# A third of the expert weights' low parts goes from VectorE to GpSimd, in a two-layer attention, Mamba and mixture-of-experts kernel

## The chip, the cores and the metric

The kernel runs on one core of a Trainium2 chip. The metric is the device time of one execution in microseconds (us). A core has TensorE for matmuls (PE in the profile, with PEld for its weight loads), VectorE (DVE), ScalarE (ACT), GpSimd (POOL), and SyncE (SP), which here only issues transfers.

## The reference

Two trunk layers are computed for 384 tokens (128 of a prompt, 256 of a sample) of width 1024: layer 0 mixes with two kinds of attention, layer 1 with a bidirectional Mamba-2 scan. After each mixer comes a grouped mixture of experts, which the change is mostly about:

```python
hp = modulate(xp, norm2_g[l], mp[3], mp[4])
scores = jax.nn.sigmoid((t @ router_w).astype(jnp.float32))
best = jnp.argmax(grp_score, axis=-1)          # one of 4 groups for each token
_, idx = lax.top_k(jnp.where(in_group, sel, -jnp.inf), TOP_K)   # 2 of its 4 experts
hid = swiglu(jnp.einsum('td,edf->tef', t, w_in))
routed = jnp.einsum('tef,efd->td', hid * gates[..., None], w_out)
shared = swiglu(t @ sh_in) @ sh_out
xp = xp + mp[5] * (routed + shared)
```

Everything is float32. Where a matmul has to be exact enough for the router, each factor is split into a rounded high part and the rest.

## The kernel before

**Split products.** A weight tile w is taken apart into `whi` (w rounded to the fp32r type, by ScalarE) and `wlo` (w minus `whi`, a `tensor_tensor` subtract of two tiles in SBUF). `mm3` (lines 1947 to 1949) then issues three fast matmuls: high by high, high by low, low by high. For the weights of the projections (the stream of `raw` tiles) GpSimd makes `wlo` (`low_step`, line 688, four instructions of 128x512 for each tile). For the experts' weights VectorE makes it (`low_e`, line 1688).

**The expert loop.** Tokens are sorted by group into blocks of 128 rows. With these inputs layer 0 has five blocks and layer 1 has four. Each engine runs a loop over the blocks. A block takes the weights of the four experts of its group, as 24 units of 128x1024 floats (0.52 MB each, `EXPERT_ORDER`). SP loads a unit into one of 12 `raw`/`raw_more` slots (line 617), ScalarE rounds it into one of 6 `whi` slots (`split_e`, line 1060), VectorE makes the low part in the matching `wlo` slot, and TensorE uses it in 6 matmuls of 512 columns. Semaphores say how far each has come: `e_in`, `e_hi`, `e_lo` and `e_used`. The slot of `raw` is free once the low part is made (SP waits for `e_lo`); the slots of `whi` and `wlo` are free once TensorE is through (ScalarE waits for `e_used`).

Between the units VectorE has other work in a fixed order (`one_block` in its `moe`): `hidden` (line 1694, gate times SiLU times the second half, reading a bank of PSUM), `turned_lo` (line 1700, the low part of the turned hidden rows, from a bank) and `blk_part` (line 1680, the low part of the next block's tokens, from two banks). The order by units of a block is 6, 7, 8, hidden 0, 9 to 12, hidden 1, 13, turned_lo 0, 14 to 16, hidden 2, 17 to 19, turned_lo 1, 20 to 22, hidden 3, turned_lo 2, 23, then unit 0 of the next block, turned_lo 3, blk_part, and units 1 to 5 of the next block.

**Ahead of the loop** VectorE makes the first six units' low parts, adds the shared expert's result to `x` (`residual`, line 1553, eight jobs `shd`), and makes the first block's low part. **After the loop** ScalarE stores the last block (`y_sb`), GpSimd gathers the tokens' rows by index (line 724), TensorE turns them (line 2323, jobs `comb`), and VectorE adds them to `x`. In layer 0 the squares of `x` for the next norm are made by ScalarE (line 857) behind these, and TensorE sums all eight by matmuls with ones (`norm_part`, line 1993), put between the last three `comb` jobs. The other norms that follow a projection (`residuals`) have VectorE add squares 1 to 6 onto the first (`add_square`, line 1334), and TensorE sums two tiles only. While the tokens' rows arrive after layer 0's loop, GpSimd makes the low parts of the first three weight tiles of layer 1.

**Filling.** Rows of `y_dram` that no block writes must hold finite numbers. GpSimd fills each layer's with 1.5 MB of `x` (`fill_results`, line 741): layer 0's after the low part of the tile `ak01`, layer 1's after that of `zw7`.

Of the kernel before, what the change touches and what calls it, by code (L numbers as in the profile page):

```python
# [23 lines left out]
F32 = mybir.dt.float32  # L24
F32R = mybir.dt.float32r
ALU = mybir.AluOpType
# [254 lines left out]
def build(nc, inp, out):  # L281
    ctx = ExitStack()
    with ctx:
# [149 lines left out]
        def sq_slot(phase, kc):  # L433
            return kc if kc < SQS else kc - SQS + phase % 2

        def sq_base(phase):
            return sum(KC - 1 - p % 2 for p in range(phase))

# [36 lines left out]
        class LoopSems:  # L475


            def __init__(self, layer):
                def own(name):
                    return sem(f"{name}_{layer}")  # L480

                self.e_in = [own(f"e_in{i}") for i in range(RAW_SLOTS)]
                self.e_lo = own("e_lo")
# [75 lines left out]
        def raw_unit(j):  # L559

            slot = j % RAW_SLOTS
            return unit(raw if slot < SLOTS else raw_more, slot)

        def bk(job):
            return bank[BANK_OF[job][0]]
# [11 lines left out]
        def _(sp):  # L577
# [12 lines left out]
            def moe(layer):  # L590
# [10 lines left out]
                sp.wait_ge(lo_done, SPLIT_NO["sow7" if layer else "wo3"] + 1)  # L601
                sp.sem_inc(ls.e_lo, RAW_SLOTS)
                count = block_count(sp)
                with sp.Fori(0, count) as it:
                    grp = sp.value_load(blk_grp[0:1, bass.ds(it, 1)], min_val=0, max_val=NGRP - 1)
                    for j in range(GRP_UNITS):
# [7 lines left out]
                        if j == SLOTS:  # L614
                            finished(sp, JOB[f"shd{layer}_{KC - 1}"])
                        sp.wait_ge(ls.e_lo, it * GRP_UNITS + (j + 1))
                        sp.dma_start(raw_unit(j), inp["experts"][grp * GRP_UNITS + (layer * NGRP * GRP_UNITS + j)]
                                     ).then_inc(ls.e_in[j % RAW_SLOTS], 16)
                sp.wait_ge(ls.e_lo, count * GRP_UNITS + RAW_SLOTS)

# [60 lines left out]
        def _(pool):  # L681
# [16 lines left out]
            def moe(layer):  # L698
# [3 lines left out]
                pool.wait_ge(place_ready, 2 * layer + 2)  # L702
                pool.wait_ge(rows_out, 48 + 64 * layer)
# [3 lines left out]
                pool.wait_ge(rows_out, 96 + 64 * layer)  # L707
                pool.dma_start(slot_row[:, :, :], row_dram[layer].rearrange("(b p) c -> p b c", p=P)).then_inc(rows_in, 16)
# [9 lines left out]
                pool.wait_ge(groups_ready, layer + 1)  # L718
                count = block_count(pool)
                pool.wait_ge(ls.y_out, count * 16 + 16)  # L720
                pool.sem_inc(pool_step, 1)  # L721
# [16 lines left out]

            def fill_results(layer):

                pool.dma_start(y_dram[layer][MIN_BLOCKS * P:, :].rearrange("(p r) f -> p (r f)", p=P),
                               x[:, :, :].rearrange("p k n -> p (k n)")).then_inc(rows_out, 16)

            low_to("ak01")
            pool.wait_ge(x_in, 16)
            fill_results(0)
            low_to("va_hi")

# [7 lines left out]
            low_to("zw7")  # L756
            taken(pool, JOB[f"comb0_{KC - 1}"])
            fill_results(1)

# [530 lines left out]
        def _(dve):  # L1290
# [370 lines left out]
            def moe(layer):  # L1661
# [23 lines left out]
                def low_e(it, j):  # L1685

                    dve.wait_ge(ls.e_hi, it * GRP_UNITS + (j + 1))
                    dve.tensor_tensor(unit(wlo, j), raw_unit(j), unit(whi, j).bitcast(F32),  # L1688
                                      ALU.subtract).then_inc(ls.e_lo, 1)

# [45 lines left out]
                last = last_block(dve)  # L1736
                for j in range(4):
                    low_e(0, j)
                for kc in range(3):
                    residual(JOB[f"shd{layer}_{kc}"], layer, 5, kc)  # L1740
                low_e(0, 4)
                for kc in range(3, 5):
                    residual(JOB[f"shd{layer}_{kc}"], layer, 5, kc)
                blk_part(0, FIRST_PERM)
                for kc in range(5, KC):
                    residual(JOB[f"shd{layer}_{kc}"], layer, 5, kc)
                low_e(0, 5)
                dve.wait_ge(rows_in, 16 * (layer + 1))
                with dve.Fori(0, last) as it:
                    one_block(it, False)  # L1750
                one_block(last, True)
                for kc in range(KC):
                    residual(JOB[f"comb{layer}_{kc}"], layer, 5, kc)

            dve.wait_ge(mod_ready, 2)
            taken(dve, JOB["turn0"])
            dve.wait_ge(rows_out, 48)
            residuals("wo", 0, 2, 1)
# [164 lines left out]
            for g in range(SSD_G):  # L1923
# [5 lines left out]
                if g + 1 < SSD_G:  # L1929
                    add_group_squares(g + 1)  # L1930
            dve.wait_ge(rows_out, 112)
            residuals("so", 1, 2, 3)
# [4 lines left out]
        def _(pe):  # L1937
# [48 lines left out]

            def norm_part(phase, k0, k1):

                n = JOB[f"norm{phase}"]
                dst = (opened(n) if k0 == 0 else bk(n))[:, 0:NTOK]  # L1990
                for kc in range(k0, k1):
                    pe.wait_ge(sq_ready, KC * phase + kc + 1)
                    ins = pe.matmul(dst, k("ones"), squares[phase][:, kc % SQS, :], start=kc == 0, stop=kc == KC - 1)  # L1993
                    ins.then_inc(sq_used if kc < KC - 1 else jobs_done, 1)
# [37 lines left out]
            for m_ in range(MOD_PIECES):  # L2032
                mod_piece((0, 0, m_))
                if m_ == 3:

                    norm_part(0, 0, KC)
            turn_mod(0, 0)
# [147 lines left out]
            def moe(layer):  # L2185
# [76 lines left out]
                with pe.Fori(0, count) as it:  # L2262
                    def e_split_in(j):
                        pe.wait_ge(ls.e_lo, it * GRP_UNITS + (j + 1 + RAW_SLOTS))

# [52 lines left out]
                for kc in range(KC):  # L2318
                    if layer < DEPTH - 1 and kc >= 5:
                        norm_part(phase + 1, 0 if kc == 5 else kc - 3, kc - 2)  # L2320
                    dst = opened(JOB[f"comb{layer}_{kc}"])
                    for t in range(TILES):
                        ins = pe.transpose(dst[:, t * P:(t + 1) * P], y_tok[:, t * D + kc * P:t * D + (kc + 1) * P],
                                           k("ident"))
                    ins.then_inc(jobs_done, 1)
# [3 lines left out]

            norm_part(2, 5, KC)  # L2330
            n = JOB["dt"]
# [353 lines left out]
```

## Time and profile before

| | before |
|---|---|
| median of 3 runs (lowest to highest) | 1229.04 us (1226.12 to 1231.22) |
| the profiled execution's own time | 1229.04 us |
| its span, first to last instruction | 1226.5 us |
| TensorE busy | 1056.9 us, 86% of the span |
| VectorE, ScalarE, GpSimd busy | 671.6, 644.6, 341.8 us |
| expert loop of layer 0, TensorE's first to last matmul | 391.7 to 568.3 us |
| expert loop of layer 1 | 1062.9 to 1204.8 us |

Busy times of TensorE come from pipelined matmuls with modelled ends: a matmul of 512 columns is shown with 0.39 us, while the next one starts 0.23 us after it. "PEclk" and "granted clock" are TensorE's clock in parts of full speed. A wait is put down to what came last.

### The profile page before, as it was taken

The numbers are of one execution on the slowest core, as the hardware profiler recorded it, in microseconds if no ns is written. First come the engines' busy times: TensorE is split into PE (matmuls) and PEld (weight loads), VectorE is DVE, ScalarE is ACT, GpSimd is POOL, SyncE is SP. The second block draws the span as 40 slices with busy tenths as digits, with TensorE's granted clock in tenths as the row PEclk, the third lists the DMA queues.
The fourth block names the chain that finished last, engine by engine and source line by source line (L and its number), as shares of the span: only waits on it lengthen the run. The fifth ranks groups of instructions, "written<-read, shape, count | busy, mean of one in ns | idle before, by whom it ended". The sixth has DMA issues, their size and how long they took to land.

```text
span 1226.5 us, 16657 instructions
## 1 busy us (share of the span) xinstructions
PE 1056.9 (86%) x5654; PEld 828.6 (68%) x5654; DVE 671.6 (55%) x1097; ACT 644.6 (53%) x1150; POOL 341.8 (28%) x291
## 2 busy tenths in 40 slices
PE   5599996896989999995879999777767899999994
PEld 1386752445945888884579999766656785678883
DVE  0342636435254999993566630176655024599992
ACT  2523532335253888885455543577765224388881
POOL 0340702005103000002236565365545620200000
PEclk9799998997999999998889999988988898999997
DMA  8743519990038999994313333555630402799983
GB/s 317 306 150 125 195 66 380 417 387 35 1 157 273 409 411 411 410 396 171 112 69 106 131 111 137 179 140 173 174 111 1 172 1 77 289 409 411 411 324 120
DMA packets 86685, 265.98 MB, mean 217 GB/s; under 512 B 7584, under 2 KB 40160, under 8 KB 73568
## 3 DMA queue, kind: packets, MB, share of 16 engines
q1 hardware_dynamic: 78496, 243.30, 52.4%
q0 software_dynamic: 3200, 12.66, 3.1%
q10 hardware_dynamic: 4928, 9.23, 2.0%
q8 instruction: 36, 0.59, 0.2%
q14 instruction: 25, 0.20, 0.1%
HBM read 244.92 MB, written 15.51 MB: 212 GB/s over the span
## 4 chain that ended last, share of the span: by engine, by line
PE 69%; ACT 8%; DVE 7%; issue 7%; DMA 5%; POOL 4%; ACTq 0%; DVEq 0%; SPq 0%; POOLq 0%
PE bank L1947 15%; PE bank L1948 15%; PE bank L1949 15%; POOL wlo L688 4%; PE bank L1971 3%; PE bank L2451 3%; PE bank L2216 2%; PE bank L2028 2%; ACT seg L1247 2%; DMA raw<-stream 2%; ACT whi L816 2%; PE bank L2191 1%; PE bank L2410 1%; ACT hn L866 1%; PE bank L1993 1%
## 5 line engine op out<-in xcount | busy, mean ns | idle before, releaser
L688 POOL TENSOR_TENSOR wlo<-raw,whi 128x512 fp32r<-128x512 f32 x168 | 222.9, 1358 | 307.6 <-ACT whi L816 307.6
L1947 PE MATMUL bank<-hhi,whi 128*128 128x384 f32 (+1 forms) x504 | 175.2, 348 | 19.2 <-POOL wlo L688 8.9
L1948 PE MATMUL bank<-hlo,whi 128*128 128x384 f32 (+1 forms) x504 | 172.1, 341 | 0.0
L1949 PE MATMUL bank<-hhi,wlo 128*128 128x384 f32 (+1 forms) x504 | 171.8, 341 | 0.0
L1688 DVE TENSOR_TENSOR wlo<-raw_more,whi 128x1024 fp32r<-128x1024 f32 x108 | 128.9, 1221 | 25.3 <-ACT whi L1060 23.1
L1060 ACT CAST whi<-raw_more 128x1024 fp32r<-128x1024 f32 x108 | 111.3, 1050 | 40.4 <-DMA raw_more<-experts 23.1
L1688 DVE TENSOR_TENSOR wlo<-raw,whi 128x1024 fp32r<-128x1024 f32 x108 | 127.4, 1218 | 4.0 <-ACT whi L1060 3.3
L1060 ACT CAST whi<-raw 128x1024 fp32r<-128x1024 f32 x108 | 111.7, 1052 | 19.7 <-DMA raw<-experts 10.0
L1947 PE MATMUL bank<-whi,blk_hi 128*128 128x512 f32 x288 | 114.0, 396 | 3.7 <-DVE wlo L1688 2.0
L1947 PEld LDWEIGHTS bank<-hhi,whi 128*128 128x128 f32 (+1 forms) x504 | 96.1, 191 | 31.1 <-POOL wlo L688 13.0
L1949 PE MATMUL bank<-whi,blk_lo 128*128 128x512 f32 x288 | 113.6, 395 | 0.0
L1948 PE MATMUL bank<-wlo,blk_hi 128*128 128x512 f32 x288 | 113.6, 395 | 0.0
L816 ACT CAST whi<-raw 128x2048 fp32r<-128x2048 f32 x42 | 79.4, 1901 | 64.3 <-PE bank L1949 40.0
L724 POOL DMA_INDIRECT y_tok<-y_rows,slot_of x6 | 5.6, 940 | 334.6 <-POOLq L721 333.4
L1949 PEld LDWEIGHTS bank<-hhi,wlo 128*128 128x128 f32 (+1 forms) x504 | 96.3, 191 | 0.5
L1948 PEld LDWEIGHTS bank<-hlo,whi 128*128 128x128 f32 (+1 forms) x504 | 96.5, 191 | 0.0
L1553 DVE SCALAR_TENSOR_TENSOR x<-bank,mod,x 128x128 f32<-128x128 f32 x96 | 33.6, 408 | 87.6 <-PE bank L1949 49.8
L1947 PEld LDWEIGHTS bank<-whi,blk_hi 128*128 128x128 f32 x288 | 54.4, 189 | 16.9 <-DVE wlo L1688 2.6
L1948 PEld LDWEIGHTS bank<-wlo,blk_hi 128*128 128x128 f32 x288 | 54.6, 189 | 11.8
L1949 PEld LDWEIGHTS bank<-whi,blk_lo 128*128 128x128 f32 x288 | 54.5, 189 | 11.6
L2451 PE MATMUL bank<-seg,xtok 128*64 128x128 f32 x384 | 34.5, 302 | 31.4 <-issue 22.7
L1947 PE MATMUL bank<-whi,ht_hi 128*128 128x512 f32 x144 | 59.2, 411 | 1.1 <-DVE ht_lo L1700 1.1
(344 smaller groups left out, 2018.2 us busy)
## 6 DMA issues: line engine op xcount, KB each, us to landing
raw<-stream SPq DMA_DIRECT2D x61, 1024.0 KB, 4.8
raw<-experts SPq DMA_DIRECT2D x108, 512.0 KB, 11.6
raw_more<-experts SPq DMA_DIRECT2D x108, 512.0 KB, 11.1
modw<-core_mods SPq DMA_DIRECT2D x32, 1024.0 KB, 8.7
rowb<-acs_rows SPq DMA_DIRECT2D x48, 256.0 KB, 5.0
shared<-shared SPq DMA_DIRECT2D x6, 1024.0 KB, 7.9
h_next<-h_blk SPq DMA_DIRECT2D x9, 512.0 KB, 10.1
y_rows<-y_sb ACTq DMA_DIRECT2D x9, 512.0 KB, 6.6
```

The lines of the kernel that those rows point to most:

```text
L688: ins = pool.tensor_tensor(wlo[:, q % SPL, w], raw[:, pos % RAW, w], whi[:, q % SPL, w].bitcast(F32), ALU.subtract)
L816: act.copy(whi[:, q % SPL, :], raw[:, pos % RAW, :]).then_inc(hi_done, 1)
L1060: act.copy(unit(whi, j), raw_unit(j)).then_inc(ls.e_hi, 1)
L1247: ins = act.activation(part, part, ACT.Exp, bias=bias3[:, t, h:h + 1], scale=1.0)
L1553: ins = dve.scalar_tensor_tensor(x[:, kc, a:e], bk(job)[:, a:e], modcol(layer, section, kc, cls), x[:, kc, a:e], ALU.mult, ALU.add)
L1688: dve.tensor_tensor(unit(wlo, j), raw_unit(j), unit(whi, j).bitcast(F32), ALU.subtract).then_inc(ls.e_lo, 1)
L1947: pe.matmul(dst, whi_, xhi_, start=first, stop=False)
L1948: pe.matmul(dst, whi_, xlo_, start=False, stop=False)
L1949: return pe.matmul(dst, wlo_, xhi_, start=False, stop=last)
L1971: ins = pe.matmul(bank[MOD_BANK][32 * grp:32 * grp + 32, :], silc[:, m_, :], w[:, grp * 512:(grp + 1) * 512], start=m_ == 0, stop=m_ == KC ...
L2028: ins = pe.matmul(dst, lhs, rhs, start=i == 0, stop=i == len(parts) - 1)
L2451: ins = pe.matmul(dst[64 * p_:64 * p_ + 64, c * P:(c + 1) * P], lhs, rhs, start=False, stop=j >= len(terms) - 2, skip_group_check=True)
```

## The change

Five edits. (1) In the expert loops GpSimd makes the low part of every third unit (`by_pool`: units 2, 5, 8, ... 23 of a block), each in one instruction of 128x1024; VectorE keeps the other 16 of 24. `e_lo` becomes two semaphores, and SP and TensorE wait for the one that belongs to the unit (`low_count`). (2) Ahead of the loop VectorE makes four units' low parts and not six, in another order among the residuals. (3) After layer 0's loop the `comb` jobs take the form of the other norms: VectorE adds squares 1 to 6, TensorE sums two tiles. `norm_part` stays only for the first norm. (4) Both layers' fills are issued together, after the low part of `aq01`. (5) The slots of the squares' tiles and the semaphore counts follow from this.

```diff
             return unit(raw if slot < SLOTS else raw_more, slot)
 
+        def by_pool(j):
+
+            return j % 3 == 2
+
+        def low_count(ls, it, j, ahead=0):
+
+            if by_pool(j):
+                return ls.e_lo_pool, it * (GRP_UNITS // 3) + (j // 3 + 1 + ahead // 3)
+            return ls.e_lo_dve, it * (GRP_UNITS - GRP_UNITS // 3) + (j - (j + 1) // 3 + 1 + ahead - ahead // 3)
+
...
-                        sp.wait_ge(ls.e_lo, it * GRP_UNITS + (j + 1))
+                        sp.wait_ge(*low_count(ls, it, j))
...
                 pool.wait_ge(groups_ready, layer + 1)
                 count = block_count(pool)
+                with pool.Fori(0, count) as it:
+                    for j in range(GRP_UNITS):
+                        if by_pool(j):
+                            pool.wait_ge(ls.e_hi, it * GRP_UNITS + (j + 1))
+                            pool.tensor_tensor(unit(wlo, j), raw_unit(j), unit(whi, j).bitcast(F32),
+                                               ALU.subtract).then_inc(ls.e_lo_pool, 1)
                 pool.wait_ge(ls.y_out, count * 16 + 16)
...
-            def fill_results(layer):
-
+            low_to("aq01")
+            pool.wait_ge(x_in, 16)
+            for layer in range(DEPTH):
                 pool.dma_start(y_dram[layer][MIN_BLOCKS * P:, :].rearrange("(p r) f -> p (r f)", p=P),
                                x[:, :, :].rearrange("p k n -> p (k n)")).then_inc(rows_out, 16)
-
-            low_to("ak01")
-            pool.wait_ge(x_in, 16)
-            fill_results(0)
             low_to("va_hi")
...
             low_to("zw7")
-            taken(pool, JOB[f"comb0_{KC - 1}"])
-            fill_results(1)
...
-                    dve.wait_ge(ls.e_hi, it * GRP_UNITS + (j + 1))
-                    dve.tensor_tensor(unit(wlo, j), raw_unit(j), unit(whi, j).bitcast(F32),
-                                      ALU.subtract).then_inc(ls.e_lo, 1)
+                    if not by_pool(j):
+                        dve.wait_ge(ls.e_hi, it * GRP_UNITS + (j + 1))
+                        dve.tensor_tensor(unit(wlo, j), raw_unit(j), unit(whi, j).bitcast(F32),
+                                          ALU.subtract).then_inc(ls.e_lo_dve, 1)
...
-                for j in range(4):
+                for j, kcs in ((0, ()), (1, (0, 1)), (3, (2, 3)), (4, (4,))):
                     low_e(0, j)
-                for kc in range(3):
-                    residual(JOB[f"shd{layer}_{kc}"], layer, 5, kc)
-                low_e(0, 4)
-                for kc in range(3, 5):
-                    residual(JOB[f"shd{layer}_{kc}"], layer, 5, kc)
+                    for kc in kcs:
+                        residual(JOB[f"shd{layer}_{kc}"], layer, 5, kc)
                 blk_part(0, FIRST_PERM)
                 for kc in range(5, KC):
                     residual(JOB[f"shd{layer}_{kc}"], layer, 5, kc)
-                low_e(0, 5)
...
-                for kc in range(KC):
-                    residual(JOB[f"comb{layer}_{kc}"], layer, 5, kc)
+                if layer == DEPTH - 1:
+                    for kc in range(KC):
+                        residual(JOB[f"comb{layer}_{kc}"], layer, 5, kc)
+                else:
+                    residuals(f"comb{layer}_", layer, 5, phase + 1)
...
-                    if layer < DEPTH - 1 and kc >= 5:
-                        norm_part(phase + 1, 0 if kc == 5 else kc - 3, kc - 2)
                     dst = opened(JOB[f"comb{layer}_{kc}"])
...
-            norm_part(2, 5, KC)
+            added_squares_sum(2)
+            last_square_sum(2)
```

## Rows read from the trace of the kernel before

**Rows 1.** Busy time by stretch, blocks of both loops (start:end; PE, PEld, DVE, ACT, POOL).

```profile
427.00:462.00 35.00, 35.00 (x162) 28.68 (x161) 32.12 (x36) 28.73 (x36) 0.00 (x0) 1.00 1.03 411
1098.00:1133.00 35.00, 35.00 (x162) 28.68 (x161) 32.33 (x37) 28.68 (x37) 0.00 (x0) 1.00 1.03 411
```

**Rows 2.** TensorE's waits inside the two loops (us in total, times, longest).

```profile
PE bank L1947 <- DVE wlo L1688: 2.0, 1, 2.0
...
PE bank L1947 <- DVE x L1553: 1.8, 1, 1.8
PE bank L1947 <- DVE ht_lo L1700: 1.1, 1, 1.1
```

**Rows 3.** VectorE's groups in the loop, all blocks (x count | busy us, mean ns | idle before).

```profile
L1694 DVE SCALAR_TENSOR_TENSOR hid_e<-bank,gate_now,sg_e 128x256 f32<-128x256 f32 x36 | 17.2, 477 | 0.0
L1700 DVE TENSOR_TENSOR ht_lo<-bank,ht_hi 128x256 fp32r<-128x256 f32 x36 | 15.0, 417 | 1.6 <-ACT ht_hi L1071 1.6
L1680 DVE TENSOR_TENSOR blk_lo<-bank,blk_hi 128x512 fp32r<-128x512 f32 x22 | 14.1, 683 | 6.7 <-ACT blk_hi L1053 6.7
```

**Rows 4.** The timeline at the ends of the loops (start us, us, engine).

```profile
378.28 4.63 DVE L1688 TENSOR_TENSOR wlo<-raw,whi 128x1024 fp32r<-128x1024 f32 x4 [0.39 <-issue]
...
391.74 0.50 PE L1947 MATMUL bank<-whi,blk_hi 128*128 128x512 f32 x1 [1.97 <-DVE wlo L1688]
...
397.26 3.78 DVE L1688 TENSOR_TENSOR wlo<-raw_more,whi 128x1024 fp32r<-128x1024 f32 x3 [5.50 <-ACT whi L1060]
...
567.86 0.40 PE L1949 MATMUL bank<-whi,ht_lo 128*128 128x512 f32 x1
...
1069.43 3.83 DVE L1688 TENSOR_TENSOR wlo<-raw_more,whi 128x1024 fp32r<-128x1024 f32 x3 [6.34 <-ACT whi L1060]
...
1204.42 0.40 PE L1949 MATMUL bank<-whi,ht_lo 128*128 128x512 f32 x1
```

**Rows 5.** GpSimd's subtracts: durations in ns, shortest, median, longest.

```profile
L688 POOL TENSOR_TENSOR wlo<-raw,whi x168: 1252/1297/1749, 38.0 to 989.2; 128x512 fp32r<-128x512 f32 x168
...
L800 POOL TENSOR_TENSOR ylo<-xf,yhi x16: 987/1311/1460, 924.4 to 951.0; 128x384 fp32r<-128x384 f32 x16
```

**Rows 6.** VectorE and GpSimd at work together: timeline, and VectorE's durations by line.

```profile
285.88 16.90 POOL L688 TENSOR_TENSOR wlo<-raw,whi 128x512 fp32r<-128x512 f32 x12 [91.99 <-ACT whi L816]
...
296.24 5.41 DVE L1489 TENSOR_TENSOR hlo<-o_sb,hhi 128x384 fp32r<-128x384 f32 x4 [1.98 <-ACT hhi L1022]
...
L1489 DVE TENSOR_TENSOR hlo<-o_sb,hhi x8: 550/1528/1620, 283.4 to 300.0; 128x384 fp32r<-128x384 f32 x8
...
L1903 DVE TENSOR_TENSOR seg<-seg,bank x48: 678/681/689, 797.3 to 911.2; 128x512 f32<-128x512 f32 x48
...
L1346 DVE TENSOR_TENSOR hn<-x,rstd x32: 546/551/558, 29.3 to 1015.4; 128x384 f32<-128x384 f32 x32
```

**Rows 7.** After layer 0's loop: timeline, and add_square's durations elsewhere.

```profile
577.00 14.76 POOL L688 TENSOR_TENSOR wlo<-raw,whi 128x512 fp32r<-128x512 f32 x12
...
582.53 3.34 DVE L1553 SCALAR_TENSOR_TENSOR x<-bank,mod,x 128x128 f32<-128x128 f32 x10 [17.43 <-PE bank L2323]
...
592.62 0.58 ACT L844 ACTIVATE rstd<-bank,kon 128x384 f32<-128x384 f32 x1 [1.00 <-PE bank L1993]
...
L1334 DVE TENSOR_TENSOR sq<-sq x6: 545/548/1436, 317.6 to 338.4; 128x384 f32<-128x384 f32 x6
L1334 DVE TENSOR_TENSOR xsq<-xsq x6: 545/650/1006, 987.3 to 1008.7; 128x384 f32<-128x384 f32 x6
```

**Rows 8.** Where the fills will stand: GpSimd's timeline, the chain, TensorE's wait.

```profile
59.91 11.46 POOL L688 TENSOR_TENSOR wlo<-raw,whi 128x512 fp32r<-128x512 f32 x8 [9.90 <-ACT whi L816]
84.09 5.27 POOL L688 TENSOR_TENSOR wlo<-raw,whi 128x512 fp32r<-128x512 f32 x4 [12.72 <-ACT whi L816]
...
77.40 4.68 DMA raw<-stream
...
PE bank L1947 <- POOL wlo L688: 0.4, 1, 0.4
```

**Rows 9.** DMA issues while layer 1's fill runs today (KB each, us to landing).

```profile
y_rows<-x POOLq DMA_DIRECT2D x1, 1536.0 KB, 10.1
...
raw<-stream SPq DMA_DIRECT2D x1, 1024.0 KB, 7.3
```

More of the change, by code:

```diff
@@ L433, in sq_slot @@
         def sq_slot(phase, kc):
-            return kc if kc < SQS else kc - SQS + phase % 2
+            return kc if kc < SQS else kc - SQS + (phase > 0)
         def sq_base(phase):
-            return sum(KC - 1 - p % 2 for p in range(phase))
+            return (KC - 1 + (KC - 2) * (phase - 1)) if phase else 0
         bank = [ctx.enter_context(nc.psum_tensor(f"bank{i}", [P, 512], F32)) for i in range(8)]
@@ L482, in __init__ @@
                 self.e_in = [own(f"e_in{i}") for i in range(RAW_SLOTS)]
-                self.e_lo = own("e_lo")
+                self.e_lo_dve, self.e_lo_pool = own("e_lo_dve"), own("e_lo_pool")
                 self.e_used = own("e_used")
@@ L601, in moe @@
                 sp.wait_ge(lo_done, SPLIT_NO["sow7" if layer else "wo3"] + 1)
-                sp.sem_inc(ls.e_lo, RAW_SLOTS)
+                sp.sem_inc(ls.e_lo_dve, RAW_SLOTS - RAW_SLOTS // 3)
+                sp.sem_inc(ls.e_lo_pool, RAW_SLOTS // 3)
                 count = block_count(sp)
@@ L615, in moe @@
                             finished(sp, JOB[f"shd{layer}_{KC - 1}"])
-                        sp.wait_ge(ls.e_lo, it * GRP_UNITS + (j + 1))
+                        sp.wait_ge(*low_count(ls, it, j))
                         sp.dma_start(raw_unit(j), inp["experts"][grp * GRP_UNITS + (layer * NGRP * GRP_UNITS + j)]
                                      ).then_inc(ls.e_in[j % RAW_SLOTS], 16)
-                sp.wait_ge(ls.e_lo, count * GRP_UNITS + RAW_SLOTS)
+                for j in (GRP_UNITS - 2, GRP_UNITS - 1):
+                    sp.wait_ge(*low_count(ls, count - 1, j, RAW_SLOTS))
             for pos in range(AT["wo0"]):
@@ L702, in moe @@
                 pool.wait_ge(place_ready, 2 * layer + 2)
-                pool.wait_ge(rows_out, 48 + 64 * layer)
+                pool.wait_ge(rows_out, 32 * DEPTH + 16 * TILES * layer)
                 for t in range(TILES):
@@ L706, in moe @@
                                             tok_row[:, t, :], None).then_inc(rows_out, 16)
-                pool.wait_ge(rows_out, 96 + 64 * layer)
+                pool.wait_ge(rows_out, 32 * DEPTH + 16 * TILES * (layer + 1))
                 pool.dma_start(slot_row[:, :, :], row_dram[layer].rearrange("(b p) c -> p b c", p=P)).then_inc(rows_in, 16)
@@ L1751, in moe @@
                 one_block(last, True)
-                for kc in range(KC):
-                    residual(JOB[f"comb{layer}_{kc}"], layer, 5, kc)
+                if layer == DEPTH - 1:
[3 more added lines that the diff above has]
+                    residuals(f"comb{layer}_", layer, 5, phase + 1)
             dve.wait_ge(mod_ready, 2)
             taken(dve, JOB["turn0"])
-            dve.wait_ge(rows_out, 48)
+            dve.wait_ge(rows_out, 32 * DEPTH)
             residuals("wo", 0, 2, 1)
@@ L1930, in _ @@
                     add_group_squares(g + 1)
-            dve.wait_ge(rows_out, 112)
             residuals("so", 1, 2, 3)
@@ L1985, in turn_mod, with first_norm_sum @@
                 ins.then_inc(jobs_done if in_core else mod_turned, 1)
[L1987 to L1993, printed above, removed]
+            def first_norm_sum():
+                n = JOB["norm0"]
+                dst = opened(n)[:, 0:NTOK]
+                for kc in range(KC):
+                    pe.wait_ge(sq_ready, kc + 1)
+                    ins = pe.matmul(dst, k("ones"), squares[0][:, kc % SQS, :], start=kc == 0, stop=kc == KC - 1)
                     ins.then_inc(sq_used if kc < KC - 1 else jobs_done, 1)
@@ L2034, in _ @@
                 if m_ == 3:
-                    norm_part(0, 0, KC)
+                    first_norm_sum()
             turn_mod(0, 0)
@@ L2263, in e_split_in @@
                     def e_split_in(j):
-                        pe.wait_ge(ls.e_lo, it * GRP_UNITS + (j + 1 + RAW_SLOTS))
+                        pe.wait_ge(*low_count(ls, it, j, RAW_SLOTS))
                     def up(i):
```

## The prediction

> **What bounds the kernel now.** I read the busy time by stretch first, then TensorE's waits inside the expert loops, then the timeline at their ends. The stretches show whole blocks in which TensorE is busy from end to end, VectorE for 32 of 35 us, and GpSimd not at all; the DMA engines are full too, at 411 GB/s [rows 1]. The waits say whether VectorE, though so busy, is ever late: in both loops together TensorE waits 4.9 us, 3.8 of it before the first matmul of a loop [rows 2]. So TensorE sets the pace: five blocks from 391.74 to 568.3 are 35.3 us each, four from 1062.9 to 1204.8 are 35.5 [rows 4]. Taking work off VectorE there can win next to nothing. The question is what GpSimd's help costs.
>
> **Edit 1, the loop.** VectorE loses 8 of 24 subtracts a block; four back to back take 4.63 us, 1.157 each [rows 4], so 9.3 us of its work go and 16 x 1.157 = 18.5 us stay. GpSimd gains 8 of 128x1024, a size that no row shows. Its 128x512 takes 1.25 us alone and its 128x384 0.99 [rows 5]. By that slope 1024 columns take 1.252 + 4 x 0.265 = 2.31 us, by twice the 512 they take 2.50. The median of the 512s is 1.297, above their shortest, so I lean to the upper end and take 2.45: 19.6 us a block. Each engine alone would fit into 35.3 us.
>
> They don't work alone. Where both subtract tiles in SBUF, VectorE's 128x384 goes from 0.55 us to a median of 1.53, while GpSimd's twelve take 16.90 us instead of 12 x 1.252 = 15.0 [rows 5, 6]. The same VectorE operation with one factor in a PSUM bank stays at 0.68 (678 to 689 ns, 48 times), though GpSimd's work lies beside it [rows 6]. `low_e` has both factors in SBUF; `hidden`, `turned_lo` and `blk_part` read a bank. The pair of a GpSimd 512 and a VectorE 384 takes 5.41 / 4 = 1.35 us. Alone they are 1.25 and 0.48 (starting four back to back), together 1.73. So they nearly take turns, and only 0.38 us per GpSimd instruction overlaps [rows 5, 6].
>
> For a block in turns: 19.6 + 18.5 - 8 x 0.38 = 35.1 us, already TensorE's pace. To that comes what VectorE does in between: 4 x 0.48 hidden, 4 x 0.42 turned_lo, 2 x 0.68 blk_part = 4.9 us, and its waits for the turned rows, (6.7 + 1.6)/9 = 0.9 [rows 3]. Six of these operations (2.7 us) follow a pair of VectorE's units and so lie beside GpSimd's turn; hidden 1, turned_lo 3, blk_part and the waits, 3.2 us, stand between two VectorE units, with one GpSimd unit (2.45 - 0.38 = 2.1 us) beside them. 1.1 us stay open: 36.2 us for a block, if no turn is lost by a unit that isn't rounded yet.
>
> A second way: while GpSimd is busy VectorE runs at 0.48/1.35 = 0.355 of its speed. GpSimd is busy 8 x 2.45 x 16.90/15.0 = 22 us. If all of that meets subtracts, they take 18.5 + 0.645 x 22 = 32.7, and the block 32.7 + 4.9 + 0.9 = 38.5; if 5.8 us of it meet the other work and the waits, 18.5 + 0.645 x 16.2 + 5.8 = 34.8. The middle is 36.6. I take 36.6, since the first way allows for no lost turn, and 34.8 and 38.5 as its ends.
>
> What a block time T costs: the low part of unit 6 of the first block is ready at about 398.5 in layer 0 (the start at 397.26 and one duration) and 1070.6 in layer 1; 113 and 89 more units follow, and 1.4 us of matmuls after the last. Today that gives (568.3 - 1.4 - 398.5)/113 = 1.490 us a unit and (1204.8 - 1.4 - 1070.6)/89 = 1.492 [rows 4], or 35.8 a block. Below that T costs nothing: six slots between ScalarE and TensorE take up the unevenness. Above it each microsecond costs 202/24 = 8.4 us in both loops. 36.6 costs 8.4 x 0.8 = +6.7 us; the ends are 0 and 8.4 x 2.7 = +23.
>
> Who is late: TensorE at `e_split_in`, at units in no fixed place, then ScalarE behind it, whose `whi` slots come free later. SP's loads wait for GpSimd's units in order, so later loads stand behind them; as the DMA engines are full today [rows 1], this queue only gets shorter. 0.
>
> *From the Trainium skill.* Behind the row of 1.35 us stands the page "SBUF — State Buffer", section "Who interferes with whom": a VectorE instruction with two SBUF inputs and a GpSimd one that reads SBUF exclude each other, for the whole instruction. The trace agrees that they exclude each other, not that it is for the whole traced duration. What that would give is the second rival.
>
> **Edit 2, the start of the loops.** VectorE drops two subtracts, one of them ahead of the last residual. But TensorE's `shd` jobs, behind the first block's gathered rows, release the last residual. I take -0.2 us; at most the two start waits would go, -3.8 [rows 2]. GpSimd starts units 2 and 5 only after its six gathers, at about 389.5, and ends at about 395; TensorE, at 1.4 us or more a unit from 391, needs unit 2 at 394 and unit 5 at 398. Hidden; a late gather would make it +1.
>
> **Edit 3, the norm after layer 0's loop.** The chain is residual (0.65 a chunk: ten instructions in 3.34 us), add, last square, sum. GpSimd makes twelve low parts from 577.0 to 591.8 beside it [rows 7], and `add_square` has both factors in SBUF. Its own rows show 0.55 alone and up to 1.0 and 1.44 beside GpSimd [rows 7]. Two residuals end at 583.8; six pairs of residual and add follow, alone 1.13 each (then the reciprocal root starts at 583.8 + 6.8 + 0.8 = 591.4), all at the longest 2.09 to GpSimd's end (about 595.4). Against 592.62 that is -1.2 to +2.8; with pairs of 1.45, near GpSimd's own turn of 1.41, it is 593.3: +0.7.
>
> **Edit 4, the fills.** GpSimd is idle from 71.4 to 84.1, so issuing costs nothing [rows 8]. But 3.1 MB leave from 71.4 on, a fill takes 10.1 us, and the load on the longest chain is issued at 77.40: 4.68 us, then rounding, low part, and TensorE, which waits 0.4 us for it already [rows 8, 9]. Beside one fill a load of the same size takes 7.3 [rows 9]. So +2.6, from 0 (fills through by then) to +5.2 (twice that, for two). Where the fills were, nothing waits for them: 0. **Edit 5** moves no instruction.
>
> **Sum.** 6.7 - 0.2 + 0.7 + 2.6 = +9.8 us on the profiled execution's 1229.04, which is also the median of the runs: 1239.
>
> **Rivals.**
> - *Hidden.* The turns fit under TensorE's pace (T at or below 35.8, for instance if a GpSimd unit takes 2.31: 36.2 - 8 x 0.14 = 35.1). For it: six slots, and VectorE's idle time before a unit's rounding is done falls beside GpSimd's turn. Then 0 + 3.1: 1232, with ends 1228 and 1235. Chance 0.29.
> - *Full exclusion.* No overlap: 19.6 + 18.5 + 1.1 = 39.2 us a block, 8.4 x 3.4 = +29, with the 3.1 of the other edits 1261. Against it: the pair of 1.35. For it: a long instruction has proportionally less outside its turn. Chance 0.12. This is the number that the skill's rule gives.
> - *Faster.* TensorE's first matmul of each loop comes earlier, because the last residual no longer stands behind a subtract: with the full 3.8 us of both starts, the 1.1 us stall of layer 1 and -1.2 in the norm, and fills and turns hidden, -6.1: 1223. It decides only if the residual and not the `shd` matmul is last there. Chance 0.07.
>
> **How the numbers follow.** Forecast 0.52 (T from 36.2 to 38.5, so 1235 to 1255), hidden 0.29, full exclusion 0.12, faster 0.07. A measurement of this kernel can tell about 0.5%, 6.1 us, from no change. Slower by more: 0.52 + 0.12 = 0.64; within: 0.29; faster: 0.07. The range goes down into the hidden case and up toward full exclusion, and leaves some 1 in 10 out on each side: 1227 to 1259.
>
> **What would show it.** In the loops: GpSimd's 128x1024 at 2.4 to 3 us; VectorE's subtract at a mean of 1.7 to 2 us instead of 1.22, some above 3; `hidden` and `turned_lo` as before; a block of 36.6 us; TensorE waiting some 7 us in both loops for `wlo` of either engine. In the norm: adds of 0.6 to 1.4 us. At 77 us: a load of about 7 us. I would be wrong if VectorE's subtracts stay near 1.2 us beside GpSimd, or if TensorE has no waits in the loops although they are long.

## The result: slower by 3.6%, and the profile after

The changed kernel takes 1272.1 us (median of 4 runs, 1269.3 to 1277.3) against 1228.4 for the kernel before on the same chip (1226.1 to 1231.2): a ratio of 1.036, 95% interval 1.033 to 1.039. That is +43.7 us where +9.8 was forecast, and outside the range of 1227 to 1259. The profiled execution's span is 1271.0 us against 1226.5.

Where the 44.5 us of span arise, read from marks in the two timelines: 2.2 ahead of layer 0's loop (TensorE starts it at 393.96 and not 391.74), 20.5 in that loop (197.0 us for five blocks, not 176.5), 7.7 between its end and layer 1's first matmul, -0.6 up to layer 1's loop, 15.0 in that loop (157.0 for four blocks, not 141.9), and -0.4 behind it. A block takes 39.4 us in layer 0 and 39.2 in layer 1.

The busy time of the changed kernel, first for a block of each loop, then for the whole loop of layer 0 (start:end, length; PE, PEld, DVE, ACT, POOL; granted clock, DMA share, GB/s):

```profile
427.00:462.00 35.00, 32.45 (x148) 26.32 (x149) 33.87 (x27) 26.17 (x32) 20.10 (x7) 1.00 0.98 378
1142.00:1177.00 35.00, 33.15 (x151) 26.32 (x149) 35.00 (x25) 26.54 (x34) 23.86 (x8) 1.00 0.97 360
...
393.96:590.99 197.03, 181.23 (x800) 143.20 (x800) 183.32 (x131) 137.29 (x172) 114.18 (x39) 0.99 0.90 341
```

Beside [rows 1] TensorE is no longer full. VectorE makes nine instructions fewer in the first stretch and twelve fewer in the second, and is busy for longer. The loop of layer 0 in the kernel before, in the same view:

```profile
391.74:568.26 176.52, 176.51 (x800) 144.06 (x800) 153.62 (x169) 137.09 (x172) 0.00 (x0) 0.99 0.96 381
```

38 of VectorE's instructions went in that loop, 44 us of work at 1.157 each, and yet its busy time rose by 30 us. The instructions that the change is about, in the changed kernel, as groups (mean ns; of each engine's subtracts one group is shown):

```profile
L1703 DVE TENSOR_TENSOR wlo<-raw,whi 128x1024 fp32r<-128x1024 f32 x72 | 154.8, 2172 | 6.4 <-ACT whi L1074 5.9 <-issue 0.5
L736 POOL TENSOR_TENSOR wlo<-raw_more,whi 128x1024 fp32r<-128x1024 f32 x36 | 107.9, 2998 | 71.9 <-ACT whi L1074 71.5
L1709 DVE SCALAR_TENSOR_TENSOR hid_e<-bank,gate_now,sg_e 128x256 f32<-128x256 f32 x36 | 17.0, 472 | 0.6 <-ACT sg_e L1080 0.6
L1715 DVE TENSOR_TENSOR ht_lo<-bank,ht_hi 128x256 fp32r<-128x256 f32 x36 | 14.8, 410 | 1.2 <-ACT ht_hi L1085 1.2
```

and their shortest, median and longest durations:

```profile
L1703 DVE TENSOR_TENSOR wlo<-raw,whi x72: 1206/1619/3476, 380.4 to 1234.0; 128x1024 fp32r<-128x1024 f32 x72
L736 POOL TENSOR_TENSOR wlo<-raw,whi x36: 2359/2768/3468, 390.9 to 1230.6; 128x1024 fp32r<-128x1024 f32 x36
```

The subtracts of both engines stretch. `hidden` and `turned_lo`, which read a bank, last as long as in [rows 3]. But TensorE waits for just these two, and hardly for a low part; its waits in the loop of layer 0 (total, times, longest), where [rows 2] have only the 2.0 us at its start:

```profile
PE bank L1960 <- DVE ht_lo L1715: 10.0, 7, 2.0
PE bank L2295 <- DVE hid_e L1709: 5.3, 5, 1.7
PE bank L1960 <- issue: 2.0, 1, 2.0
PE bank L1960 <- DVE wlo L1703: 0.3, 2, 0.2
```

The rows suggest that the short operations are late because they stand in VectorE's queue behind a subtract that is held up; a timeline further down shows one such case. The norm after the loop, in the timeline, beside [rows 7]:

```profile
599.26 14.71 POOL L700 TENSOR_TENSOR wlo<-raw,whi 128x512 fp32r<-128x512 f32 x12
605.12 2.04 DVE L1567 SCALAR_TENSOR_TENSOR x<-bank,mod,x 128x128 f32<-128x128 f32 x6 [17.29 <-PE bank L2334]
607.11 7.28 DVE L1348 TENSOR_TENSOR msq<-msq 128x384 f32<-128x384 f32 x1
614.31 0.73 DVE L1567 SCALAR_TENSOR_TENSOR x<-bank,mod,x 128x128 f32<-128x128 f32 x2
614.96 0.54 DVE L1348 TENSOR_TENSOR msq<-msq 128x384 f32<-128x384 f32 x1
...
620.12 1.62 PE L2013 MATMUL bank<-msq,kon 128*128 128x384 f32 x2 [10.56 <-DVE msq L1348]
621.54 1.49 PE L2019 MATMUL bank<-msq,kon 128*128 128x384 f32 x2
623.06 0.58 ACT L858 ACTIVATE rstd<-bank,kon 128x384 f32<-128x384 f32 x1 [2.99 <-PE bank L2019]
```

One add of 0.54 us takes 7.28: it ends at 614.39, 0.42 us after GpSimd's row of twelve subtracts (599.26 + 14.71 = 613.97).

### The profile page after: what moved, and what is told of

It reads as the page before. It is cut to its first block, busy times and chain, and to the rows that moved or that the text cites. A ratio compares the mean times of both kernels' runs of the same rounds, so it can differ in the third digit from the quotient of the medians.

```text
span 1271.0 us, 16662 instructions
## 1 busy us (share of the span) xinstructions
PE 1063.0 (84%) x5642; PEld 826.7 (65%) x5642; DVE 728.4 (57%) x1031; ACT 644.7 (51%) x1150; POOL 551.9 (43%) x363
## 4 chain that ended last, share of the span: by engine, by line
PE 43%; DVE 20%; issue 15%; ACT 9%; DMA 6%; POOL 5%; SPq 1%; DVEq 0%; ACTq 0%; POOLq 0%
DVE wlo L1703 11%; PE bank L1960 8%; PE bank L1962 8%; PE bank L1961 8%; POOL wlo L700 4%; PE bank L1984 4%; PE bank L2463 2%; PE bank L2041 2%; DMA raw<-experts 2%; ACT seg L1261 2%; ACT whi L830 2%; DMA raw<-stream 2%; ACT whi L1074 1%; PE bank L2204 1%; DMA slot_rows<-tok_row,slot_of 1%
## 5 line engine op out<-in xcount | busy, mean ns | idle before, releaser
L1703 DVE TENSOR_TENSOR wlo<-raw,whi 128x1024 fp32r<-128x1024 f32 x72 | 154.8, 2172 | 6.4 <-ACT whi L1074 5.9
L1703 DVE TENSOR_TENSOR wlo<-raw_more,whi 128x1024 fp32r<-128x1024 f32 x72 | 144.5, 2043 | 8.5 <-ACT whi L1074 8.4
L736 POOL TENSOR_TENSOR wlo<-raw_more,whi 128x1024 fp32r<-128x1024 f32 x36 | 107.9, 2998 | 71.9 <-ACT whi L1074 71.5
L736 POOL TENSOR_TENSOR wlo<-raw,whi 128x1024 fp32r<-128x1024 f32 x36 | 103.5, 2878 | 63.0 <-ACT whi L1074 63.0
```

The source lines that it names most:

```text
L736: pool.tensor_tensor(unit(wlo, j), raw_unit(j), unit(whi, j).bitcast(F32), ALU.subtract).then_inc(ls.e_lo_pool, 1)
```

## The experiments

All are the kernel before with one part of the change or a variant of it. "Units" are those that GpSimd takes in each block.

### Each edit alone

`a1_split` is edit 1 only:

```diff
+            return j % 3 == 2
```

> The kernel before with edit 1 alone (every third unit's low part on GpSimd in the expert loops). Theory 'turns' (VectorE's subtract with two inputs in SBUF and GpSimd's shut each other out for whole instructions): the loops take 39.3 us a block as in the changed kernel, 20.5 + 15.0 us more in the two loops, and the norm behind layer 0's loop keeps its time: 1229 + 35.5 = about 1264 us. Rival 'other edits' (the order of units and residuals ahead of the loop, or the norm, carry a good part of the loss): under 1250.

Measured: 1264.7 us, ratio 1.030 (1.027 to 1.032), +36.5. Its loop of layer 0 is the changed kernel's: 197.0 us, with 10.1 us of waits for `ht_lo` and 3.9 for `hid_e`. Edit 1 is five sixths of the loss, and it lies in the loops.

`a2_norm` is edit 3 only:

```diff
+                    residuals(f"comb{layer}_", layer, 5, phase + 1)
...
+            added_squares_sum(2)
+            last_square_sum(2)
```

> The kernel before with edit 3 alone (VectorE adds the squares after layer 0's loop). In the changed kernel one add of squares took 7.28 us, from its start to the end of GpSimd's run of twelve subtracts, and the stretch lost 7.7 us. Theory 'shut out for the whole run' : the same here, an add of 7 us, 1236 to 1237 us. Rival 'chance of the moment' (the add lost one turn or more only by its phase; the rows of before show adds of 1.0 and 1.44 us beside such runs): adds of 1 to 1.5 us and 1229 to 1231 us.

Measured: 1236.8 us, ratio 1.007 (1.004 to 1.009), +8.2. The same long add is there without edit 1: 7.53 us.

`a3_fills` is edit 4 only:

```diff
+            low_to("aq01")
+            pool.wait_ge(x_in, 16)
+            fill_results(0)
+            fill_results(1)
```

> The kernel before with edit 4 alone (both fills after the low part of aq01). The changed kernel's trace has TensorE waiting 1.5 us instead of 0.4 at 90 us and is 2.0 us behind at the start of the first norm of the mixture. Theory 'one late load': +1.1 us in all, at 90 us. Rival: +2 us, because the missing fill at 129 us moves something in the attention too. Either is within the measurement of a kernel, so the trace's times at 90, 196 and 340 us decide.

Measured: 1231.9 us, ratio 1.003 (1.001 to 1.005), +3.7. In its one trace the two fills left at 68.3 us and TensorE waited 0.5 us near 90; in the changed kernel they left at 70.9 and it waited 1.5, against 0.4 before. Where the 3.7 us lie is therefore not shown: in that trace, of an execution of 1229.6 us, the norm ahead of the mixture starts at 339.20 against 339.12 before. Neither expectation is decided. The three alone add up to 48.4, the change measured 43.7; each figure is uncertain by 2 to 3 us.

### Does the SBUF access of both engines cause it?

`b1_one_input`: edit 1, but VectorE's low part is an operation of the same size with a single SBUF input, a broadcast zero. It leaves out VectorE's low parts.

```diff
-                        dve.tensor_tensor(unit(wlo, j), raw_unit(j), unit(whi, j).bitcast(F32),
-                                          ALU.subtract).then_inc(ls.e_lo_dve, 1)
+                        zero = no_rows[:, 0:1].to_broadcast([P, UNIT]).unsqueeze(2)
+                        dve.tensor_reduce(unit(wlo, j), zero, AX.X, ALU.max).then_inc(ls.e_lo_dve, 1)
```

> Edit 1 alone, but VectorE's instruction in the loop is a reduce of one broadcast zero of the same 1024 results: one input in SBUF, no second one. It leaves out VectorE's low parts (they become zero), GpSimd's are made as before. Theory 'turns': nothing shuts the two out, VectorE's instruction takes its time alone (1.1 to 1.3 us) throughout, GpSimd's 2.36 to 2.45, and the block goes back to 35.3 to 35.8 us, about 1229 us. Rival 'slow units' (GpSimd's unit is simply late for TensorE, or frees its slot of raw too late): the block stays above 37.5 us and the time above 1247 us.

Measured: 1229.3 us in its single timing, against 1227.9: the loss is gone, and so are TensorE's waits for `hid_e` and `ht_lo`, but for one of 0.6 us. Its groups show both engines at their own speed:

```profile
L1709 DVE TENSOR_REDUCE wlo<-no_rows 128x1024 fp32r<-128x1024 f32 x144 | 173.8, 1218 | 95.3 <-ACT whi L1079 93.0 <-issue 0.5
L737 POOL TENSOR_TENSOR wlo<-raw_more,whi 128x1024 fp32r<-128x1024 f32 x36 | 86.7, 2407 | 76.2 <-ACT whi L1079 76.2
```

So GpSimd's 128x1024 takes 2.41 us by itself, and the loss of edit 1 is gone once VectorE's operation has a single SBUF input. The run changes two things at once, the number of inputs and what is read (no tile of weights any more). That it is the number is supported by [rows 6], where an operation with one factor in a bank keeps its 0.68 us.

### How the loss goes with number, length and place

The same edit 1 with other units for GpSimd, or with each unit in two instructions:

```diff
-            return j % 3 == 2
+            return j % 6 == 5           # b3_sixth: 5 11 17 23
+            return j % 4 == 3           # b5_quarter: 3 7 11 15 19 23
+            return j % 12 in (8, 10)    # d3_sixth_tight: 8 10 20 22
+            return j % 12 in (1, 4, 7)  # d1_quarter_away: 1 4 7 13 16 19
+            return j % 12 in (1, 3, 7)  # e1_no_23: 1 3 7 13 15 19
+            return j % 12 in (1, 3, 5, 7)  # d2_third_away: 1 3 5 7 13 15 17 19
...
+                            for i in range(2):          # b2_halves, with j % 3 == 2
+                                w = slice(i * UNIT // 2, (i + 1) * UNIT // 2)
```

> Before with edit 1 alone, but GpSimd takes every sixth unit (4 of 24 a block; VectorE keeps 20). Theory A, whole instructions in turns and nothing else: a block needs 4 x 2.41 + 20 x 1.157 = 32.8 us of turns, with the 1.1 us of open work 33.9, below TensorE's 35.8: no loss, 1229 us, and no waits of TensorE for the turned rows or the hidden rows in the loops. Theory B, what costs is not the sum but each subtract that GpSimd's instruction holds up, with VectorE's hidden, turned_lo and the rest queued behind it and TensorE waiting for those: half as many GpSimd instructions cost about half of what eight cost (36.7 us): 1247 us, with TensorE waiting some 14 us for ht_lo and hid_e in both loops.

> Before with edit 1 alone, but GpSimd takes every fourth unit (6 of 24 a block; VectorE keeps 18). Theory A: 6 x 2.41 + 18 x 1.157 = 35.3 us of turns, with 1.1 open 36.4, 0.6 over TensorE's 35.8, at 8.4 us for each: +5, 1234 us. Theory B: three quarters of 36.7: +27, 1256 us.

> Before with edit 1 alone, eight units a block for GpSimd as in the change, each in two instructions of 128x512. If the overlap of 0.38 us belongs to each GpSimd instruction (as with the 512s in the trace of before), a block takes 16 x 1.25 + 18.5 - 16 x 0.38 + 1.1 = 33.5 us: hidden, about 1229 us. If there is no overlap in this loop at any length (whole turns): 16 x 1.25 + 18.5 + 1.1 = 39.6 us, about 1265 as with the whole instruction. If short instructions let VectorE in earlier, so that fewer of its short operations come late for TensorE (theory B of the other runs): about 1245. In the trace VectorE's subtract then shows medians near 2.5 us at worst instead of up to 3.4.

> Before with edit 1 alone; GpSimd takes a quarter of the units, as many as in the run with every fourth unit (+44 us), but others: 1, 4, 7, 13, 16, 19 and not 3, 7, 11, 15, 19, 23. What counts is that none of the units 20 to 23 and 0 is GpSimd's. Theory A, a block costs the sum of the turns (35.3 + 1.1 us for both sets), or anything else that goes by the number of GpSimd's units: the same +44, 1272 us. Theory B, what costs is where VectorE is held up: hidden 3, turned_lo 2 and turned_lo 3 are needed soonest after they can be made (some 1.7 us of slack behind units 20 to 22 and 23, 0, against 3.3 or more for the others), and they stand behind units that now meet no GpSimd turn: at most +5, 1229 to 1234 us, and TensorE's waits for hid_e and ht_lo in the loops gone.

> Before with edit 1 alone; GpSimd takes eight units a block, as in the change, but 1, 3, 5, 7, 13, 15, 17, 19 and not 2, 5, 8, ... 23. Sum of the turns as in the change, 8 x 2.41 + 16 x 1.157 = 37.8 us a block, 2.0 above the 35.8 that cost nothing. If the sum of the turns is a floor, it costs at least 8.4 x 2.0 = +17 us wherever the units stand (1246), and by theory B not much more; if only the number counts, +36.7 (1265) as with every third unit; if only the place counts and there is no floor, 1229 to 1234.

> Before with edit 1 alone; GpSimd takes four units a block, as many as in the run with every sixth unit (no loss), but 8, 10, 20 and 22 and not 5, 11, 17 and 23. The sum of the turns is 32.8 us. Theory A: 1229 us. Theory B: units 20 and 22 hold VectorE at 21 and ahead of hidden 3, the tightest place: TensorE waits for hid_e once in each block, 1 to 2.8 us for nine blocks, so +9 to +25: 1238 to 1254 us.

> Before with edit 1 alone; GpSimd takes a quarter, units 1, 3, 7, 13, 15, 19: the set that cost 44 us (3, 7, 11, 15, 19, 23) with only 11 and 23 exchanged for 1 and 13. The set 1, 4, 7, 13, 16, 19 cost 17. In the trace of the first, TensorE waits 2.8 us a block for hid_e; there GpSimd's unit 23 holds VectorE's units 20 to 22, behind which hidden 3 is queued. Theory B', the hold-up by unit 23 is the whole difference: about 17 us, 1246. Theory E, it is the spacing of units 15 and 19, or 3 and 7 (as dense as before): about 44 us, 1272. In either case VectorE's subtracts are held up for some 1.8 us per GpSimd instruction.

Ratios to the kernel before, with 95% intervals, and the loop of layer 0. "Held" is worked out: VectorE's busy time in that loop, less the 153.6 us of before without 1.157 for each instruction that went, divided by GpSimd's instructions there. For `d1_quarter_away`: 173.8 - (153.6 - 27 x 1.157) = 51.4, over 29 it is 1.77.

| kernel | GpSimd's units | ratio | block, us | VectorE busy in the loop, us | held per GpSimd instruction, us |
|---|---|---|---|---|---|
| before | none | | 35.3 | 153.6 | |
| b3_sixth | 4 | 1.000 (0.999 to 1.001) | 35.4 | 158.7 | 1.49 |
| d3_sixth_tight | 4 | 1.002 (1.001 to 1.003) | 35.3 | 162.5 | 1.60 |
| d1_quarter_away | 6 | 1.014 (1.013 to 1.016) | 37.1 | 173.8 | 1.77 |
| e1_no_23 | 6 | 1.014 (1.012 to 1.016) | 37.0 | 173.2 | 1.75 |
| b5_quarter | 6 | 1.035 (1.033 to 1.038) | 40.4 | 171.3 | 1.81 |
| d2_third_away | 8 | 1.029 (1.027 to 1.031) | 39.4 | 181.8 | 1.82 |
| a1_split | 8 | 1.030 (1.027 to 1.032) | 39.4 | 180.9 | 1.83 |
| b2_halves | 8, in 16 halves | 1.013, one timing | 37.2 | 166.6 | 0.74 |

Against the expectations: `b3_sixth` (1228.6 us) and `d3_sixth_tight` (1230.9) came out as theory A had them, `e1_no_23` (1246.1) as B', `b2_halves` (1245.2) as its third case with 1245, `d2_third_away` (1263.3) near the 1265 of "only the number counts". `b5_quarter` (1272.9) and `d1_quarter_away` (1245.5) fit neither of their theories. So no single theory holds in all of them. Three things follow.

*A unit moved costs VectorE more than it saves.* It loses 1.157 us of work and is held up for 1.5 us (four units a block) to 1.8 (six or eight). So its busy time rises with every unit moved, whichever they are. With four units it still has room and next to nothing is lost, which is what the rival "hidden" had for eight. With six or more TensorE waits.

*The sum of the turns does not give the block's time.* It is smaller with six units (35.3 us a block) than with eight (37.8), but `b5_quarter` is slower than `a1_split`. In halves it is larger (16 x 1.25 + 18.5 = 38.5), yet the kernel is faster by 19 us: VectorE gets in between two halves (its longest subtract there is 2.33 us, against 3.48 in the changed kernel), and a unit in two halves holds it up for 1.5 us and not 1.8.

*The place counts once VectorE has no lead.* `b5_quarter` and `e1_no_23` have the same number of units and the same held time, and differ in units 11 and 23 against 1 and 13 alone: +44 against +17 us. The timeline of `b5_quarter` at the end of a block, VectorE, GpSimd, ScalarE and TensorE:

```profile
459.17 5.66 DVE L1708 TENSOR_TENSOR wlo<-raw_more,whi 128x1024 fp32r<-128x1024 f32 x3
464.75 0.47 DVE L1714 SCALAR_TENSOR_TENSOR hid_e<-bank,gate_now,sg_e 128x256 f32<-128x256 f32 x1
...
461.20 2.55 POOL L737 TENSOR_TENSOR wlo<-raw_more,whi 128x1024 fp32r<-128x1024 f32 x1 [4.50 <-ACT whi L1079]
...
465.75 0.38 ACT L1090 CAST ht_hi<-bank 128x256 fp32r<-128x256 f32 x1 [3.56 <-PE bank L2302]
...
465.28 0.44 PE L2302 MATMUL bank<-kon,hid_e 128*128 128x128 f32 x2 [2.78 <-DVE hid_e L1714]
```

VectorE's units 20 to 22 take 5.66 us, because unit 23 on GpSimd stands in the way of the last. `hidden` 3 is queued behind them, and TensorE waits 2.78 us for it, in each of the five blocks. Nothing makes up for it: ScalarE, whose next operation in order is the rounding of the turned rows, stands idle for 3.56 us as well and rounds no unit ahead, and VectorE is idle for 30.6 us of the loop, against 11.8 in `e1_no_23`. There the same three units of VectorE take 3.48 us, as no turn of GpSimd falls on them, and the waits are short. First the waits of `b5_quarter`, then that row and the waits of `e1_no_23`, for the loop of layer 0:

```profile
PE bank L2302 <- DVE hid_e L1714: 14.0, 5, 2.8
...
455.20 3.48 DVE L1709 TENSOR_TENSOR wlo<-raw_more,whi 128x1024 fp32r<-128x1024 f32 x3
...
PE bank L2303 <- DVE hid_e L1715: 3.3, 5, 0.7
...
PE bank L1968 <- DVE ht_lo L1721: 1.0, 5, 0.2
```

The waits are 10.7 us of the 16.9 by which the loop of `b5_quarter` is longer. Most of the rest is TensorE's clock, which the mean granted clock of the loop shows (0.96 against 0.99), first `b5_quarter`, then `e1_no_23`:

```profile
391.60:593.46 201.86, 186.11 (x800) 148.47 (x800) 171.29 (x139) 138.06 (x172) 81.93 (x29) 0.96 0.90 335
391.16:576.17 185.01, 180.67 (x800) 143.68 (x800) 173.17 (x142) 137.19 (x172) 83.15 (x29) 0.99 0.93 359
```

After four of the five waits of 2.8 us the granted clock falls to 0.50 (1.2 GHz), and for some matmuls of 512 columns the next one starts 0.43 us later and not 0.23. Worked out from the granted clock of each microsecond, that costs 6.8 us in this loop behind its start, and as much in layer 1's; in `e1_no_23` it costs nothing in the first. So a long wait costs more than its own length. In the changed kernel's two loops the clock stays at 1.00 behind their starts.

My guess which place is the tight one was wrong all the same for `d3_sixth_tight`: 20 and 22 on GpSimd cost 2.7 us in all and nothing in the loop of layer 0. That VectorE has a lead there with four units, and does not make those two units itself, is my reading; no run separates the two. And `d2_third_away`, with GpSimd away from the end of the block, gains nothing on `a1_split`: four of GpSimd's units stand among seven in the first part of each half block, and TensorE waits 10.3 us for `hid_e` in the loop of layer 0, up to 2.1 at a time, and 3.7 for low parts.

### The long add in the norm

`c1_gaps`: edit 3 only, and each of GpSimd's twelve subtracts after the loop waits until its predecessor is done.

```diff
+                elif q in after_loop:
+                    ins.then_inc(low_gap, 1)
+                    pool.wait_ge(low_gap, (q - after_loop[0]) * (LOW_STEPS - 1) + i + 1)
```

> Before with edit 3 alone (the norm after layer 0's loop by VectorE's adds), and each of GpSimd's twelve 128x512 subtracts beside it waits until the one before it is done. Theory C, VectorE's add can only come in when GpSimd leaves a gap between two of its instructions, and its unbroken row of twelve leaves none: with the gaps the first add takes at most 1.5 us and not 7.5, all six together some 8 us less the rest, and the norm's reciprocal root starts near 595 and not 603: about 1229 us. Theory D, it is the squares' tile or another property of the add: it still takes 7 us or more, 1237 us.

Measured: 1229.8 us in its single timing, against 1228.7. Its timeline:

```profile
576.29 17.28 POOL L690 TENSOR_TENSOR wlo<-raw,whi 128x512 fp32r<-128x512 f32 x12
...
584.17 0.56 DVE L1341 TENSOR_TENSOR msq<-msq 128x384 f32<-128x384 f32 x1
584.65 0.73 DVE L1560 SCALAR_TENSOR_TENSOR x<-bank,mod,x 128x128 f32<-128x128 f32 x2
585.30 0.98 DVE L1341 TENSOR_TENSOR msq<-msq 128x384 f32<-128x384 f32 x1
...
595.52 0.58 ACT L851 ACTIVATE rstd<-bank,kon 128x384 f32<-128x384 f32 x1 [3.41 <-PE bank L2016]
```

The adds take 0.56 to 0.98 us, and GpSimd's row 17.28 and not 14.70 as in `a2_norm`. With a gap behind each of GpSimd's instructions VectorE gets its turn; in the unbroken row it got none. The reciprocal root still starts 13.3 us after the first residual, where before it was 592.62 - 582.53 = 10.1 [rows 7]. Of these 3.2 us about 1.7 are the row of residuals and adds, which ends 10.3 us after its start and not 8.5, and 1.5 are TensorE's sum behind it.

That sum is partly a matter of the clock. In the changed kernel TensorE has been without work for 10.6 us (6.4 in `c1_gaps`), and its four matmuls run at a granted clock of 0.50, the lower of its two levels (1.2 GHz). The norm ahead of the mixture in the kernel before has the same four matmuls, after a wait of 1.4 us, at 1.00. First the changed kernel; then that norm's last add, one of its matmuls and its reciprocal root:

```profile
620.00:623.10 3.10, 2.90 (x4) 1.18 (x4) 0.13 (x2) 0.11 (x2) 0.00 (x0) 0.50 0.00 0
...
338.42 0.55 DVE L1334 TENSOR_TENSOR sq<-sq 128x384 f32<-128x384 f32 x1
L2006 PE MATMUL bank<-sq,kon x2: 486/486/486, 339.8 to 340.2; 128*128 128x384 f32 x2
340.68 0.58 ACT L844 ACTIVATE rstd<-bank,kon 128x384 f32<-128x384 f32 x1 [1.62 <-PE bank L2006]
```

From the end of the last add to the reciprocal root it is 1.7 us there and 3.1 in the changed kernel: the lower clock costs 1.4 us. After layer 0's loop the kernel before had TensorE busy with `comb` and the squares in turn, at a granted clock of 1.00 from 588 to 592.6.

## Why the prediction was wrong, by its own steps

**What bounds the kernel, and the kind of loss: right.** Taking work off VectorE won nothing. The two engines' subtracts exclude each other, GpSimd's 128x1024 takes 2.41 us by itself (2.45 was taken), and the operations that read a bank are not stretched. `b1_one_input` shows that without VectorE's second SBUF input nothing of the loss is left.

**The size of edit 1: this step failed.** "Only 0.38 us per GpSimd instruction overlaps" was taken from pairs of a 128x512 and a 128x384, and eight times 0.38 was subtracted for the block. In these terms a block of T has 24.3 us of VectorE's own (18.5 + 4.9 + 0.9), and the rest is what GpSimd holds up: 12.3 us in the 36.6 that were taken, 1.5 for each instruction. It measured 1.83 in `a1_split`, 14.6 us (1.89 in the changed kernel). Without the overlap the first way gives 8 x 2.41 + 18.5 + 1.1 = 38.9 against 39.4 measured. So the rival "full exclusion" (39.2 us a block) had the size, with a chance of 0.12. For this pattern the rule of the Trainium skill, "SBUF — State Buffer", section "Who interferes with whom", priced it better than the pair of short instructions did: the longest durations agree with its whole instructions (a subtract of 1.21 us lasts up to 3.48 beside one of 2.41). Its other rule, that a VectorE instruction with at most one SBUF input, outside the modes that use both port pairs, doesn't contend, is what `b1_one_input` shows with 1218 ns. But the sum of whole turns is no law: `b5_quarter` should have had 36.4 us a block by it and had 40.4, and `b2_halves` 39.6 and had 37.2. So that it comes so near to 39.4 for the changed kernel is in part luck.

**What a block costs: too low.** "Below 35.8 T costs nothing" took off the lead that VectorE has on the units, spread over the loop. 39.4 us should have cost 8.4 x 3.6 = 30 us; the two loops of the changed kernel are 20.5 + 15.0 = 35.5 longer, the whole of (39.3 - 35.4) x 9 = 35. With eight units the lead gave nothing back, for TensorE did not wait for units.

**Who is late: wrong.** The waits were expected at `e_split_in`, for `wlo` of either engine, some 7 us in both loops. There are 28.8 us behind the loops' starts, 27.9 of them for `ht_lo` and `hid_e`. (A wait is counted from the modelled end of the matmul before it. By the starts of the matmuls 17.8 of the 20.5 us in layer 0's loop lie ahead of these two.) The text had these two as "hidden and turned_lo as before", which is true of their durations and not of their place in the queue. VectorE's lead on the units protects the low parts; it does not protect an operation that can start only when TensorE has finished a product.

**Edit 2: as said, next to nothing.** The start waits of both loops are there as before (2.0 and 1.8 us). GpSimd's first units ran from 390.9 behind the gathers, some 1.4 us later than taken. Layer 0's loop starts 2.2 us late, but 2.0 of that are there at the norm ahead of the mixture already (341.15 against 339.12), so 0.2 are left for this edit; it was not tried by itself.

**Edit 3: wrong by a factor of ten.** +0.7 was forecast, with +2.8 at most; 7.7 us lie there, and the edit alone measured +8.2. Of the terms: all adds undisturbed would give -1.2, as said. "All at the longest 2.09" bounded each pair by a longest add of 1.44, where one took 7.28 (+6.7 over its own 0.54). And "0.8" from the last add to the reciprocal root was 3.1 (+2.3): 1.4 because TensorE had been idle and had the lower clock, and 0.9 because 0.8 was too little at the full clock too, where the norm ahead of the mixture takes 1.7. -1.2 + 6.7 + 2.3 = +7.8.

**Edit 4: the size about right, the place shown in part.** +2.6 was taken, from 0 to +5.2; alone it measured +3.7 (1.5 to 5.8 by its interval). In the changed kernel the load issued at 77.39 us took 5.76 us, where 4.68 was measured before and 7.3 taken, and TensorE waited 1.1 us longer for it near 90 us; another 0.9 us arose by the norm ahead of the mixture. In the trace of the edit alone that load took 4.74 us and nothing was lost. That the sum fits is thus partly luck.

## What to carry to other kernels

Before giving a part of one engine's two-input SBUF work to another engine that shares its access, compare what the giver saves by a unit (here 1.16 us) with how long the taker's instruction holds it up (here 1.8): if the second is more, the giver only gets fuller, and the move is free just as long as the giver has idle time. Then look in the giver's queue for the short operations that the bounding engine can't do without, and ask how long each may be late; a transfer of work that adds up in total can still stop the kernel at one of them. When TensorE is made to wait, or a reduction is taken off it, count the matmuls that follow at the clock of an engine that has just been idle.

## What the runs showed of the hardware that was not expected

- A VectorE add with both inputs in SBUF was shut out for the rest of an unbroken row of GpSimd's subtracts, six instructions, 7.28 us (7.53 in `a2_norm`), while in [rows 6] the same pair of engines took turns one by one. With a gap after each of GpSimd's instructions the longest add was 0.98 us. Why the turns alternate in one unbroken row and not in the other stays open.
- Copying 128x4 floats (`gate_now`, 0.16 us before) lasted up to 2.98 us at 392.66 in the changed kernel, beside GpSimd's subtracts. The Trainium skill, "SBUF — State Buffer", section "Who interferes with whom", names copies among the operations that can take both of VectorE's port pairs and then contend with GpSimd; the trace agrees with it in this copy, which no run here tried by itself.
- Two GpSimd instructions of 128x512 hold VectorE up for less than one of 128x1024 does: 2 x 0.74 against 1.83 us.
- After waits of 2.8 us in a loop where it is otherwise busy, TensorE's granted clock fell to 0.50 four times of five (`b5_quarter`, layer 0), after the waits of up to 2.0 us in `a1_split` once in that loop, and after those of the changed kernel never. What decides it is not shown.
